# The RWKV-7 recurrence on 64x64 tiles: six of ten chunks kept in the other half of the partitions

### What does this kernel compute?

```python
def wkv_scan(s0, r, w, k, v, kk, a, reverse):
    def step(s, inp):
        r_t, w_t, k_t, v_t, kk_t, a_t = inp
        sa = jnp.einsum('bhij,bhj->bhi', s, -kk_t)
        s = s * w_t[:, :, None, :] + sa[..., None] * (kk_t * a_t)[:, :, None, :] + v_t[..., None] * k_t[:, :, None, :]
        return s, jnp.einsum('bhij,bhj->bhi', s, r_t)
...
y_f, kd_f, s_f = direction(0, s0_f, False)
y_b, kd_b, s_b = direction(1, s0_b, True)
y = y_f + y_b
```

### Which lines change?

In the first four chunks everything stays with its head's partitions. For the other six, what O1 and O2 give lies in the other head's partitions (`side`). In the levels, Y is written to the other half from where its factors lie, X comes back, and XT stays with Y. The last level's XT returns to its head's side. The matmuls that go straight and those that cross are interleaved in O1, O2, X with XT, QK, RM and the new values; banks of two chunks are filled two at a time. GpSimd makes the first XT in two pieces of 64 partitions, one per half. A new semaphore orders the first products into a QK bank.

```diff
-        TRIPLES = [(c, c + 2) for c in range(0, NC, 2)]
-        PAIRED = [(0, 4), (4, 8), (8, NC)]
-        SINGLES = [(0, 4), (4, NC)]
+        CROSSED = 4
+        TRIPLES = [(0, 2), (4, 6), (2, 4), (6, 8), (8, NC)]
+        LAST_TRIPLE = {CROSSED: 2, NC: 4}
+        PAIRED = [(0, CROSSED), (CROSSED, 8), (8, NC)]
+        SINGLES = [(0, CROSSED), (CROSSED, NC)]
...
+        def other(e):
+            return head(1 - e)
+
+        def side(e, c):
+
+            return head(e) if c < CROSSED else other(e)
...
+            def triples(n, name, gs, step, lhs, rhs):
+
+                for g in gs:
+                    key, (a, b) = (n, name, g), TRIPLES[g]
+                    if step == 0:
+                        empty(wait, key)
+                    for e in range(2):
+                        last = nc.tensor.matmul(triple_bank(key)[side(e, a), step, :], lhs(head(e), a + step), rhs(head(e), a + step),
+                                                start=True, stop=True)
+                    if a + step == b - 1:
+                        last.then_inc(filled, 1)
...
-                    single(n, "Y%d" % l, g, one(SPB, 0), one(ANX, 2))
+                    for c in range(a, b):
+                        for e in range(2):
+                            last = nc.tensor.matmul(single_bank(y_key)[other(e), c - a, :], SPB[head(e), c, 0, :], ANX[head(e), c, 2, :],
+                                                    start=True, stop=True)
+                    last.then_inc(filled, 1)
...
-                        single(n, "X%d" % l, g, one(XT_, 0), one(Y_, 0))
-                    single(n, "XT%d" % l, g, one(Y_, 0), one(XT_, 0))
+                    for c in range(a, b):
+                        if l < LEVELS - 1:
+                            for e in range(2):
+                                last_x = nc.tensor.matmul(single_bank(x_key)[other(e), c - a, :], XT_[head(e), c, 0, :],
+                                                          Y_[head(e), c, 0, :], start=True, stop=True)
+                            if c == b - 1:
+                                last_x.then_inc(filled, 1)
+                        for e in range(2):
+                            to = head(e) if l < LEVELS - 1 else other(e)
+                            last = nc.tensor.matmul(single_bank(t_key)[to, c - a, :], Y_[head(e), c, 0, :], XT_[head(e), c, 0, :],
+                                                    start=True, stop=True)
+                    last.then_inc(filled, 1)
...
-                for g, chunks in enumerate(TRIPLES):
-                    key = (n, "O1", g)
-                    products(key, triple_bank(key), chunks, one(F, B), some(F, A, K))
-                    if g == 0 and before is not None:
-                        need((before, "RM", 2))
-                    beside(g)
...
+                o1((0, 1), 0)
+                o1((0, 1), 1)
+                if before is not None:
+                    need((before, "RM", 2))
+                beside(0)
+                o1((2, 3), 0)
+                beside(1)
+                o1((2, 3), 1)
+                beside(2)
+                o1((4,), 0)
+                o1((4,), 1)
+                beside(3)
...
-                for g, (a, b) in enumerate(PAIRED):
-                    key = (n, "QK", g)
-                    need((n, "AE", g))
-                    empty(wait, key)
-                    for c in range(a, b):
-                        for e in range(2):
-                            out = paired_bank(key)[head(e), c - a, :]
-                            nc.tensor.matmul(out, F[head(e), c, K, :], some(F, R, K)(head(e), c), start=True, stop=False)
-                            last = nc.tensor.matmul(out, AE[head(e), c, 1, :], some(SPB, 1, 3)(head(e), c), start=False, stop=True)
-                    last.then_inc(filled, 1)
-                for g, chunks in enumerate(PAIRED):
-                    key = (n, "RM", g)
-                    products(key, paired_bank(key), chunks, one(AE, 0), some(SPB, 1, 3))
...
+                need((n, "AE", 0))
+                empty(wait, QKS[0])
+                empty(wait, QKS[1])
+                for c in range(4, 8):
+                    last = of_keys(1, c, c == 4)
+                last.then_inc(first_kr, 1)
+                of_keys(0, 0, True)
+                of_solved(0, 0)
+                wait(first_kr, 2 * n + 1)
+                need((n, "AE", 1))
+                for c in range(1, 4):
+                    of_solved(1, c + 3)
+                    of_keys(0, c, False)
+                    of_solved(0, c)
+                of_solved(1, 7)
...
+                need((n, "AE", 2))
+                for c in (1, 2):
+                    of_solved(2, c + 7)
+                    of_state(0, c)
+                of_state(0, 3)
...
+                for c in range(4):
+                    of_state(1, c + 4)
+                    new_values(c)
+                empty(wait, RMS[2])
+                for c in (4, 5):
+                    of_state(2, c + 4)
+                    new_values(c)
+                for c in range(6, NC):
+                    new_values(c)
...
-                            pool.tensor_tensor(XT_[:, a:b, 0, :], SPB[:, a:b, 0, :], spread(scan_mask(M_LEVEL + (1 - d) * C, C), b - a),
-                                               ALU.mult).then_inc(xt0_ready, 1)
+                            pool.wait_ge(x0_ready, 2 * n + g + 1)
+                            for e in range(2):
+                                pool.tensor_tensor(XT_[other(e), a:b, 0, :], SPB[head(e), a:b, 0, :],
+                                                   spread(scan_mask(M_LEVEL + (1 - d) * C, C)[head(e)], b - a),
+                                                   ALU.mult).then_inc(xt0_ready, 1)
```

More of the change, by code:

```diff
@@ L1844, in build @@
         step_made, step_read, y_made, y_read = sem("step_made"), sem("step_read"), sem("y_made"), sem("y_read")
+        first_kr = sem("first_kr")
         first_in, sw_in, fin_out, tail_sq = sem("first_in"), sem("sw_in"), sem("fin_out"), sem("tail_sq")
@@ L1872, in spread @@
         def spread(m, count):
-            return m.unsqueeze(1).to_broadcast([P, count, m.shape[1]])
+            return m.unsqueeze(1).to_broadcast([m.shape[0], count, m.shape[1]])
         def flat(a):
@@ L1980, in level @@
                     xs, ts = "X%d" % (l - 1), "XT%d" % (l - 1)
-                for g in range(2):
+                for g, (a, b) in enumerate(SINGLES):
                     if l == 1:
@@ L1985, in level @@
                         need((n, xs, g))
-                    single(n, "Y%d" % l, g, one(SPB, 0), one(ANX, 2))
-                for g in range(2):
+                    y_key = (n, "Y%d" % l, g)
+                    empty(wait, y_key)
+                    for c in range(a, b):
[3 more added lines that the diff above has]
+                    last.then_inc(filled, 1)
+                for g, (a, b) in enumerate(SINGLES):
                     need((n, "Y%d" % l, g))
                     if l == 1:
-                        wait(xt0_ready, 2 * n + g + 1)
+                        wait(xt0_ready, 4 * n + 2 * g + 2)
                     else:
                         need((n, ts, g))
+                    x_key, t_key = (n, "X%d" % l, g), (n, "XT%d" % l, g)
                     if l < LEVELS - 1:
-                        single(n, "X%d" % l, g, one(XT_, 0), one(Y_, 0))
-                    single(n, "XT%d" % l, g, one(Y_, 0), one(XT_, 0))
+                        empty(wait, x_key)
+                    empty(wait, t_key)
+                    for c in range(a, b):
[10 more added lines that the diff above has]
+                    last.then_inc(filled, 1)
             def round_of(key, lhs, src):
@@ L2033, in unit, with o1, o2 @@
                 wait(abr_ready, 3 * n + 3)
-                for g, chunks in enumerate(TRIPLES):
-                    key = (n, "O1", g)
-                    products(key, triple_bank(key), chunks, one(F, B), some(F, A, K))
-                    if g == 0 and before is not None:
-                        need((before, "RM", 2))
-                    beside(g)
-                wait(k_ready, n + 1)
[L2041 to L2044, removed]
+                def o1(gs, step):
+                    triples(n, "O1", gs, step, one(F, B), some(F, A, K))
+                def o2(gs, step):
+                    triples(n, "O2", gs, step, one(F, A), some(F, I, B + 1))
+                o1((0, 1), 0)
[10 more added lines that the diff above has]
+                beside(3)
+                wait(k_ready, n + 1)
+                o2((0, 1), 0)
+                o2((0, 1), 1)
+                beside(4)
+                o2((2, 3), 0)
+                beside(5)
+                o2((2, 3), 1)
+                beside(6)
+                o2((4,), 0)
+                o2((4,), 1)
                 if prep:
@@ L2090, in unit, with of_keys @@
-                for g, chunks in enumerate(PAIRED):
-                    key = (n, "RM", g)
```

(52 more changed lines are left out.)

### What does the profiler show before the change?

How to read it: one execution, slowest core, us unless ns; L and a number is a source line. 1 busy time by engine, 2 the same in 40 slices (tenths; PEclk the granted TensorE clock), 3 DMA queues, 4 the chain that set the end, 5 groups by cost and what they waited for, 6 DMA issues and landing times.

```text
span 1978.2 us, 43851 instructions
## 1 busy us (share of the span) xinstructions
PE 1874.4 (95%) x18240; PEld 1720.6 (87%) x18240; DVE 1058.2 (53%) x1859; ACT 771.7 (39%) x1220; POOL 601.9 (30%) x334
## 2 busy tenths in 40 slices
PE   5899999999999999999997998989899999999996
PEld 3775799999999998778876887878799999999996
DVE  4489655442144546957656566666555443144423
ACT  4111435552155534327544332323335553155521
POOL 2300153444344454111111111111344443344442
PEclk7999999999999999899998999999999999999998
DMA  8666432222222221121110000000022222122221
GB/s 350 256 247 235 168 139 75 74 81 75 68 74 72 80 77 48 50 78 33 38 65 2 3 3 2 3 2 3 18 75 65 75 74 87 61 75 74 82 81 60
DMA packets 35345, 159.67 MB, mean 81 GB/s; under 512 B 3937, under 2 KB 4449, under 8 KB 28561
## 3 DMA queue, kind: packets, MB, share of 16 engines
q1 hardware_dynamic: 32832, 152.02, 21.9%
q10 hardware_dynamic: 1872, 3.61, 0.5%
q0 software_dynamic: 512, 2.13, 0.3%
HBM read 154.73 MB, written 3.01 MB: 80 GB/s over the span
## 4 chain that ended last, share of the span: by engine, by line
PE 82%; DVE 9%; ACT 3%; issue 3%; POOL 2%; DMA 1%; SPq 0%; DVEq 0%; PEldq 0%; POOLq 0%; PEld 0%; ACTq 0%
PE ps L220 17%; PE ps L222 17%; PE ps L221 17%; PE ps L1964 10%; PE ps L2003 2%; PE ps L705 2%; PE ps L1943 2%; PE ps L725 2%; PE ps L366 2%; PE ps L1260 1%; DMA arena<-in_mod_w 1%; PE ps L1539 1%; PE ps L1541 1%; PE ps L1540 1%; PE ps L2087 1%
## 5 line engine op out<-in xcount | busy, mean ns | idle before, releaser
L259 POOL TENSOR_TENSOR w_lo<-wslot,w_hi 128x1024 fp32r<-128x1024 f32 x130 | 313.0, 2408 | 701.6 <-ACT w_hi L254 699.7
L220 PE MATMUL ps<-xa_hi,w_hi 128*128 128x322 f32 (+1 forms) x1440 | 446.1, 310 | 0.0
L222 PE MATMUL ps<-xa_hi,w_lo 128*128 128x322 f32 (+1 forms) x1440 | 445.9, 310 | 0.0
L221 PE MATMUL ps<-xa_lo,w_hi 128*128 128x322 f32 (+1 forms) x1440 | 445.0, 309 | 0.0
L254 ACT ACTIVATE w_hi<-wslot 128x1024 fp32r<-128x1024 f32 x130 | 138.1, 1063 | 349.0 <-PE ps L222 289.4
L220 PEld LDWEIGHTS ps<-xa_hi,w_hi 128*128 128x128 f32 x1440 | 271.8, 189 | 0.2
L221 PEld LDWEIGHTS ps<-xa_lo,w_hi 128*128 128x128 f32 x1440 | 271.3, 188 | 0.2
L222 PEld LDWEIGHTS ps<-xa_hi,w_lo 128*128 128x128 f32 x1440 | 271.2, 188 | 0.0
L1964 PE MATMUL ps<-arena 64*64 64x64 f32 (+2 forms) x5760 | 243.3, 238 | 15.0 <-DVE arena L2289 12.6
L1964 PEld LDWEIGHTS ps<-arena 64*64 64x64 f32 x5760 | 214.5, 136 | 31.4 <-DVE arena L2289 16.7
L220 PE MATMUL ps<-hid_hi,d_hi 128*128 128x320 f32 x704 | 218.0, 310 | 4.2 <-POOL hid_lo L1139 4.2
(11 more groups left out here) (226 smaller groups left out, 3302.1 us busy)
## 6 DMA issues: line engine op xcount, KB each, us to landing
arena<-in_mod_w SPq DMA_DIRECT2D x48, 1024.0 KB, 6.9
wslot<-in_ffn_up SPq DMA_DIRECT2D x88, 512.0 KB, 3.4
wslot<-in_ffn_down SPq DMA_DIRECT2D x32, 704.0 KB, 4.1
wslot<-in_cd_w SPq DMA_DIRECT2D x22, 512.0 KB, 3.5
wslot<-in_w_out SPq DMA_DIRECT2D x16, 512.0 KB, 3.5
wslot<-in_ab_w SPq DMA_DIRECT2D x12, 512.0 KB, 8.3
x<-in_x_fm SPq DMA_DIRECT2D x2, 1280.0 KB, 7.4
out_y<-arena ACTq DMA_DIRECT2D x8, 320.0 KB, 2.4
```

What stands on the lines that cost most here:

```text
L220: nc.tensor.matmul(out, wh[:, m], hi[:, kk, t], start=(kk == first), stop=False)
L221: nc.tensor.matmul(out, wh[:, m], lo[:, kk, t], start=False, stop=False)
L222: last = nc.tensor.matmul(out, wl[:, m], hi[:, kk, t], start=False, stop=(kk == (k_all - 1 if end is None else end)))
L259: pool.tensor_tensor(wl[:, :], wslot[:, s, 0:tile_cols[base]], wh[:, :], ALU.subtract).then_inc(lo_ready, 1)
```

### How fast was the old version?

| | before |
|---|---|
| time, median of 3 runs | 1978.84 us (1977.51 to 1978.99) |
| the profiled execution's span | 1978.2 us |
| TensorE matmul busy | 1874.4 us (95%) |
| VectorE busy | 1058.2 us (53%) |
| ScalarE busy | 771.7 us (39%) |
| GpSimd busy | 601.9 us (30%) |
| the recurrence's products (L1964) on the chain that ended last | 10% of the span |
| mean granted TensorE clock | 0.980 |
| four of the eight units, one after the other, from new values to new values | 45.21, 48.32, 45.20, 49.92 us |

### Did it help?

Change in run time: -1.6%.

The kernel after the change takes 1947.2 us (median of 4 runs, 1941.79 to 1949.4) against 1978.83 us before (4 runs, 1977.51 to 1978.99): a ratio of 0.9835, 95% interval 0.9819 to 0.9851, 31.6 us less. The profiled execution, the slowest of the four, spans 1947.6 us.

What follows compares the result with a forecast made beforehand. TensorE was taken to set the pace in the levels. Gains of 2.0 and 2.2 less 0.7 make 3.5 us a unit, 28 over eight units, less 2 for the last unit and new waits: 1953 us, range 1935 to 1977.

Steps and rivals of the forecast that it cites:

- That four tiles halve the time of what is interleaved over them: Interleaved matmuls on two diagonal tiles: time follows the columns, so two more idle tiles could halve it.
- strongest counter-case: Weight loads make the 30 ns, 64-column pairs gain nothing, GpSimd and paired banks add about 1 us a unit: 1986 us; slower 0.12.
- The 60 ns: Pace read from the profile before: a record of 128 columns every 60 ns, 2.40 us for 40.
- QK, RM and the new values give 2.2 us a unit of the 4.5 at best: QK, RM and new values take about 9 us; 4.5 less at best, 2.2 counted because VectorE's evictions of 0.69 stand between.
- O1 and O2 give nothing, since VectorE sets the pace there: O1 and O2: no gain, as VectorE takes 0.56 us per bank and the chain's steps between.
- The levels give 2.0 us a unit on four tiles: X and XT pairs in the levels: 9.6 us a unit, 4.8 less at best, 2.0 counted as evictions and side work come nearer.
- GpSimd's two pieces give 0.7 us a unit back: GpSimd's start of XT: two pieces per group, each as long as the whole (0.99 us for six chunks), cost 0.7 a unit.

### Why was the prediction right, and where its terms were not?

The forecast was 1953 us in a range of 1935 to 1977; the kernel took 1947.2, and the direction and the size held. Two of its terms were wrong and nearly cancelled, so that the total came so near is in part luck.

**Main cause.** The gain is the work of all four 64x64 tiles at once, in two stretches of each unit: QK to the new values (8.88 to 6.24 us) and O1 with O2 (8.88 to 6.80). With the new order and GpSimd's two pieces kept but nothing crossing, so that only two tiles work, the kernel took 1990.61 us, slower than before by 0.6%. With the levels alone put back on two tiles, and the first XT made by GpSimd in one piece as before, it took 1945.82 us, as fast as the whole change. So the crossing is worth 43 us against the same order on two tiles, and what the change keeps of it in the end comes from these two stretches; 0.9 us a unit of that is the new order's, in O1 and O2.

**That four tiles halve the time of what is interleaved over them: right.** X and XT come at 14.5 ns a record where they came at about 30. The forecast's strongest counter-case was that the weight loads make the 30 ns, so that four tiles gain nothing on 64 columns. That they gain nothing is refuted. Whether the loads or the streams made the 30 ns stays open, since both came twice as fast. The 60 ns that the forecast read for a record of 128 columns has the last record's tail in it; start to start it was 55, which changes no term.

**QK, RM and the new values give 2.2 us a unit of the 4.5 at best: right in size, but not for the reason given.** Measured 2.64. The forecast held the rest back for VectorE's evictions, yet TensorE is busy for all of this stretch before and after (8.88 and 6.24 us), so it does not wait for them. What keeps the stretch from halving is products that still go straight with no crossed ones beside them: the first 20 records of QK take 1.26 us and the last 39 of the new values 1.33.

**O1 and O2 give nothing, since VectorE sets the pace there: wrong.** Measured 2.08 us a unit, about 14.5 us over seven units. Before, VectorE was busy 6.74 of 8.88 us. In a round an eviction waited 0.16 to 0.18 us for TensorE, where a bank's products stand behind the chain's part, and the chain's part waited 0.28 us for VectorE. So the hand-over between the two engines made the round of 0.92 us, not VectorE's busy time alone; now it is 0.72 us, and VectorE is busy 6.27 of 6.80. The order alone, with nothing crossing, gives 0.9 of it (7.97 us, TensorE busy throughout), four tiles the other 1.2.

**The levels give 2.0 us a unit on four tiles: right for the tiles.** With GpSimd in one piece, the third unit's levels took 23.32 us on two tiles and 21.18 on four, 2.1 less; the whole kernel took 1945.82 and 1926.4 us, 2.4 less a unit. (On four tiles the one piece leaves out the swap of the halves; the products are the same.)

**GpSimd's two pieces give 0.7 us a unit back: the term that was most undersized.** With one piece instead of two the kernel took 1926.4 us, 20.8 less. In the second and third units, at full clock with and without, the pieces cost 1.60 us (37.34 to 35.74) and 1.52 us (40.05 to 38.53): they delay not only the first XT but the second group's addition, so TensorE waits twice. At 1.55 us for eight units that is an estimate of 12 us; the other 8 or so go with the lower clock: the fifth unit, which ran in part at half clock, was 4.49 us longer with the pieces (42.37 against 37.88), where the third, which does the same work at full clock, was 1.52 us longer. The levels, with this term in, were to take 1.3 us less a unit; over seven units they became 3.6 us longer in all.

So the right total hides an error of about 2 us a unit each way. What stays open: which of the waits brings the clock down. No run kept TensorE busy through GpSimd's waits, so the share of the clock is worked out from units at either level, not tried by itself.

### What carries over to other kernels?

Where matmuls of 64x64 alternate between two diagonal tiles, the two crossed tiles are free capacity, and writing some of the results to the other half of the partitions opens them; interleave straight with crossed, as here in different PSUM banks (one bank for both was not tried). Products that find no partner keep the old pace. Price what must move data between the halves first: a piece of 64 partitions took as long on GpSimd as one of 128, and on the path to the first level it undid the whole gain of the levels (20.8 us against 19.4). In a stretch where two engines hand work to and fro, the pace is the round trip; a faster engine shortens it even when the other looks like the limit, until that one has no gap left.

### What was not expected of the hardware?

TensorE's granted clock answered to the change. Over the first seven units its mean was 0.99 before, 0.94 after and 0.99 with GpSimd in one piece, and four of the six half-clock stretches in the units stood behind the first level's waits. The runs of the kernel after differ more than those before (1941.79 to 1949.4 us against 1977.51 to 1978.99), and they order by clock: 0.974 in the fastest, 0.969 in the slowest. It was not the faster products by themselves that cost clock, since with GpSimd in one piece the products were as fast: the longer waits for GpSimd left TensorE idle, and part of the gain went back that way.
